# Sample attention: the mean-square chain moved to the head of each tick, with a third buffer for the roots

### Which function is being tuned?

```python
def rms_norm(x, g):
    xf = x.astype(jnp.float32)
    y = xf * lax.rsqrt(jnp.mean(xf * xf, axis=-1, keepdims=True) + EPS)
    return (y * g.astype(jnp.float32)).astype(x.dtype)
...
        ks = rms_norm(kv[..., 0, :], k_norm[1])
        vs = kv[..., 1, :]
...
        s2 = jnp.einsum('btghd,bgtnrd->bgthnr', q, ks).astype(f32)
        s2 = s2 - slopes[None, :, None, :, None, None] * dist.astype(f32)[:, :, :, None]
...
        p2 = masked_softmax(s2.reshape(b_, g_, tq, h_, n * r), ok[:, :, :, None].reshape(b_, g_, tq, 1, n * r))
        o_s = jnp.einsum('bgthnr,bgtnrd->btghd', p2.reshape(s2.shape).astype(vs.dtype), vs)
```

### What does the change do?

In each tick, `means` of chunk t+1 goes before `spreads` of chunk t-1 on TensorE. On ScalarE, Ln, Exp and Square of chunk t+1 go before the squares of chunk t+2. On VectorE, the two root operations of chunk t+1 go from the end of the tick to just behind the masking of chunk t-1, ahead of `vector_side` and of the copy of the turned probabilities. The inverse roots get three buffers in place of two, and ScalarE's wait for the spreading matmuls goes back three chunks in place of two.

```diff
-               ("impb", 72), ("bl0", 72), ("bl1", 72)]:
+               ("impb", 72), ("bl0", 72), ("bl1", 72), ("r2", P)]:
...
-    mean, inv, u = [w[f"m{k}"] for k in range(2)], [w[f"r{k}"] for k in range(2)], w["u"]
+    mean, inv, u = [w[f"m{k}"] for k in range(2)], [w[f"r{k}"] for k in range(3)], w["u"]
...
-            mm = pe.matmul(spread[:, P * a:P * (a + 1)], sel[:, a], inv[n % 2], start=True, stop=True)
+            mm = pe.matmul(spread[:, P * a:P * (a + 1)], sel[:, a], inv[n % 3], start=True, stop=True)
...
# VectorE, the same block taken from behind vector_side and the copy pt
+                if 0 <= t + 1 < last:
+                    n = t + 1
+                    m, r = mean[n % 2], inv[n % 3]
+                    v.wait_ge(*A.at(seg, f"rs{n}"))
+                    v.scalar_tensor_tensor(out=m, in0=meansq[:, 0:P], scalar=EPS, in1=u, op0=ALU.add,
+                                           op1=ALU.mult).then_inc(*V.step(f"u{n}"))
+                    v.wait_ge(*V.own())
+                    v.scalar_tensor_tensor(out=r, in0=m, scalar=3.0, in1=r, op0=ALU.subtract,
+                                           op1=ALU.mult).then_inc(*V.step(f"r{n}"))
                 vector_side(v, i, k)
...
# ScalarE, the same block taken from behind the squares of chunk t+2
+                if 0 <= t + 1 < last:
+                    n = t + 1
+                    r = inv[n % 3]
+                    act.wait_ge(*T.at(seg, f"ms{n}"))
+                    if n >= 3:
+                        act.wait_ge(*T.at(seg, f"rb{n - 3}"))
...
# TensorE
+                if 0 <= t + 1 < last:
+                    means(pe, t + 1)
                 if 0 <= t - 1 < last:
                     spreads(pe, t - 1)
-                if 0 <= t + 1 < last:
-                    means(pe, t + 1)
                 if 0 <= t < last:
                     scores(pe, t)
```

More of the change, by code:

```diff
@@ L2400, in _ @@
             for t, i, k in ticks():
+                if 0 <= t + 1 < last:
[4 more added lines that the diff above has]
+                        act.wait_ge(*T.at(seg, f"rb{n - 3}"))
+                    act.activation(r, meansq[:, 0:P], ACT.Ln, bias=c.c("eps")).then_inc(*A.step())
+                    act.wait_ge(*A.own())
+                    act.activation(r, r, ACT.Exp, scale=-0.5).then_inc(*A.step())
+                    act.wait_ge(*A.own())
+                    if n >= 1:
+                        act.wait_ge(*V.at(seg, f"u{n - 1}"))
+                    act.activation(u, r, ACT.Square).then_inc(*A.step(f"rs{n}"))
                 if 0 <= t + 2 < last:
@@ L2408, in _ @@
                                        *A.step(f"sq{n}"))
[L2409 to L2421, removed]
                 if 0 <= t - 4 < last:
```

### Where does the old version spend its time?

The page is one execution under the profiler, slowest core; times in us unless marked ns, Lnnn a source line. Parts: engine busy times, 40 slices in busy tenths (PEclk is TensorE's granted clock), DMA queues, the critical chain, the costliest instruction groups (busy, mean ns, idle before and its releaser), DMA issues. The chain is left out here.

```text
span 3259.8 us, 63325 instructions
## 1 busy us (share of the span) xinstructions
PE 2639.1 (81%) x25568; PEld 2040.4 (63%) x25568; DVE 1495.4 (46%) x2994; ACT 751.1 (23%) x1744; POOL 625.9 (19%) x408
## 2 busy tenths in 40 slices
PE   4999229995388997969799783789778888699988
PEld 2554119994168997964444362566555556599988
DVE  3112985554624664010233415555577771466600
ACT  0002103430011222110111101344555660222210
POOL 0000000010005664300000000333111110366531
PEclk8998559996598998989899885889899998899989
DMA  2110000001012222212588210000556651122231
GB/s 92 58 64 14 0 6 4 11 28 54 13 39 86 84 81 86 85 76 112 187 311 291 93 54 0 1 1 1 194 189 196 196 170 52 60 84 79 63 110 63
DMA packets 107834, 276.12 MB, mean 85 GB/s; under 512 B 13353, under 2 KB 14250, under 8 KB 105450
## 3 DMA queue, kind: packets, MB, share of 16 engines
q1 hardware_dynamic: 107626, 273.18, 25.0%
HBM read 264.42 MB, written 16.97 MB: 86 GB/s over the span
## 5 line engine op out<-in xcount | busy, mean ns | idle before, releaser
L327 PE MATMUL ps<-parts 128*128 128x288 f32 x6336 | 848.2, 296 | 84.8 <-POOL parts L301 84.8
L327 PEld LDWEIGHTS ps<-parts 128*128 128x128 f32 x6336 | 847.3, 189 | 85.5 <-issue 85.5
L301 POOL TENSOR_TENSOR parts<-kept,parts 128x1024 fp32r<-128x1024 f32 (+1 forms) x120 | 271.8, 2267 | 196.4 <-ACT parts L296 189.5
L306 POOL TENSOR_TENSOR parts<-kept 128x1024 fp32r<-128x1024 f32 x88 | 169.2, 1923 | 524.4 <-DMA kept<-in_wall 332.4
L532 PE MATMUL ps<-mix 128*128 128x512 f32 (+1 forms) x768 | 209.6, 436 | 27.8 <-DVE mix L462 27.8
L1551 PE MATMUL ps<-mix,kept 128*128 128x512 f32 (+1 forms) x544 | 227.7, 578 | 0.0
L1233 DVE TENSOR_TENSOR kept<-kept,ps 128x576 f32 x32 | 24.2, 755 | 422.1 <-PE ps L327 293.7
L532 PEld LDWEIGHTS ps<-mix 128*128 128x128 f32 x768 | 116.6, 192 | 120.9 <-issue 92.9
L1551 PEld LDWEIGHTS ps<-mix,kept 128*128 128x128 f32 x544 | 101.6, 195 | 119.6 <-issue 119.6
L1925 POOL TENSOR_SCALAR mix<-kept 128x896 f32<-128x896 f32 x16 | 40.4, 2523 | 641.2 <-SPq L1915 641.2
L1150 PE MATMUL ps<-kept,mix 128*128 128x288 f32 x512 | 128.6, 414 | 28.4 <-DMA mix<-in_wall 28.4
(11 more groups left out here) (397 smaller groups left out, 4701.9 us busy)
## 6 DMA issues: line engine op xcount, KB each, us to landing
mix<-in_cmp_pool SPq DMA_DIRECT2D x256, 256.0 KB, 4.9
mix<-in_slc_pool SPq DMA_DIRECT2D x192, 256.0 KB, 3.6
kept<-in_wall SPq DMA_DIRECT2D x88, 512.0 KB, 3.6
mix<-in_wall SPq DMA_DIRECT2D x48, 512.0 KB, 3.6
kept<-in_wdown SPq DMA_DIRECT2D x32, 704.0 KB, 4.0
kept<-in_slc_pool SPq DMA_DIRECT2D x64, 256.0 KB, 3.6
out_s_win<-in_state_win SPq DMA_DIRECT2D x1, 8064.0 KB
mix<-in_wkv SPq DMA_DIRECT2D x1, 6144.0 KB, 17.1
```

What stands on the lines that cost most here:

```text
L301: return e.tensor_tensor(low.bitcast(F32R), whole, high, ALU.subtract)
L306: e.tensor_tensor(high.bitcast(F32R), whole, c.c("one").to_broadcast([P, whole.shape[1]]), ALU.mult).then_inc(*steps.step())
L327: mm = pe.matmul(out, l[:, f, :].bitcast(F32R), m[:, first + f, a:b].bitcast(F32R), start=first + f == 0 and k == 0, stop=last and f == n ...
```

### How long did it take before?

| | |
|---|---|
| median of 3 runs | 3258.3 us |
| profiled execution | 3261.61 us, span 3259.8 us |
| PE busy | 2639.1 us, 81% |
| DVE busy | 1495.4 us, 46% |
| ACT busy | 751.1 us, 23% |
| sample attention, 2400 to 2500 us | PE 82.57, DVE 74.06, ACT 61.05 us busy |

### Faster or slower?

Change in run time: +2.1%.

The changed kernel took 3329.98 us (median of 4 runs, 3327.0 to 3331.37), the kernel before beside it 3262.07 us: 2.06% slower, ratio 1.0206 with a 95% interval of 1.0185 to 1.0228. The forecast was 3276 us, slower, with a range up to 3294.

The account below looks back on a forecast made before the run. It took sample attention as bound by TensorE waiting for VectorE, and VectorE where side work is long. +2.2 (loop) and +1.5 (probabilities), less 1 to 1.5, gave +2.3 x 8 = +18 us: 3276 us, 8 in 10 between 3252 and 3294.

Parts of the forecast that it names:

- A loop of 4.8 us, for +2.2 us: Sample attention: mean squares, spreading, copy and update close a loop of at least 4.8 us a tick; +2.2 us a sample.
- four or five ticks of 0.56 us: Ticks without side work, four or five in nine, go from 4.24 us to the loop's 4.8 us.
- Nothing is lost where VectorE is the bottleneck: Ticks with long VectorE side work: the same operations follow each other on VectorE in another order, no cost priced.
- +1.5 us at the compressed probabilities: Once a sample: probabilities come later by the update pair (0.6 us), mean squares stand before the next spreading (0.95 us).
- the 0.95 of the sum: Estimated time of the mean squares on TensorE, about 0.95 us, between 0.75 and 1.08.
- The 34.5 us wait of the mean squares goes, and 1 to 1.5 us are won back: TensorE's wait for the root update goes as it stands; stalls, low clock and value-product wait return 1 to 1.5 us a sample.
- +2.3 us a sample: Net of the loop, compressed probabilities and won-back time; over 8 samples +18 us.
- The other way that the forecast named: Loop stays hidden, 34.5 us won back, plus 1.2 x 8 at the probabilities: 3234 us; faster by over 0.3%: chance 0.16.

### Why was the prediction right in its sign and wrong in its size?

**The main cause.** The change made the kernel 2.06% slower (3262.07 to 3329.98 us) because TensorE now does the mean squares of chunk t+1 ahead of the spreading matmuls of chunk t-1. The mean squares wait for the root update of the tick before, and that update stands on VectorE behind the spread copy and two more operations, which wait for the spreading. So update, mean squares, spreading, copy, masking and the next update form a ring of 4.88 us a tick, where ticks without side work took 4.13 us. With TensorE's order alone put back the kernel took 3277.52 us, 1.0043 times the kernel before: 1.6 of the 2.1% are gone. With TensorE's new order alone it took 3371.58 us, 1.0331 times, slower than the whole change, since VectorE's side work is then inside the ring. In the changed kernel nearly half of this loss hangs on a second thing, VectorE's second root operation, which now meets GpSimd's mask add: with that operation alone put back behind the side work the kernel took 3298.99 us, 1.0112 times.

The terms of the forecast follow, each for one sample, which is nine ticks, k = 0 to 8; k = 1 waits for the compressed probabilities, k = 2 and 4 have VectorE's long side work, k = 7 and 8 have none.

**A loop of 4.8 us, for +2.2 us.** The loop was right, and with it the sign. It measured 4.88 us in the changed kernel and in each variant that kept TensorE's new order and the early update. Its terms held: mean squares 1.01 us (estimated at 0.95), spreading to copy 1.19, copy to end of update 2.54, handover 0.14. What it costs was sized a little low: it sets k = 3, 5, 7 and 8, and at full clock each went from 4.13 to 4.88 us, 3.0 us together. The forecast had four or five ticks of 0.56 us, from one tick of 4.24 us that is longer than its like.

**Nothing is lost where VectorE is the bottleneck, since the same operations follow each other on it in another order.** This is the step that failed. The operations are the same, but not their lengths: moved directly behind the masking, the second root operation runs beside GpSimd's mask add, which starts 0.10 us ahead of it, and takes 1.10 us and not 0.29. k = 2 and 4 lost 1.3 us. With this operation alone put back behind the side work they took 5.88 and 6.53 us, for 5.97 and 6.54 before: there nothing is lost, as forecast. And TensorE's low clock became more frequent in the ticks behind them (k = 3 and 5), where the ring now makes it dearer: 10 of 14 such ticks had it (8 of 14 before), and took 6.03 to 6.64 us where the ring takes 4.88. With the operation put back it was 1 of 14, and the whole kernel was 31 us of the 68 faster (3298.99 us, ratio 1.0112). That is still 40 us over the kernel before beside it, where the forecast had 18; the rest is in the other terms. The two mechanisms are no sum of independent parts: with VectorE's early root operations alone, the second one as long in 54 of 72 executions, the kernel took 3252.49 us, less than before. What the long operation costs in that order was not measured.

The trace before had the sign of it: the second root operation's median is 0.29 us and its maximum 1.10, and the scaling of the compressed probabilities (L2251), which then ran beside the mask add, took 1.22 us; after, it takes 0.35.

```profile
2511.34 1.22 DVE L2251 TENSOR_SCALAR mix<-mix 128x255 f32<-128x255 f32 x1
...
2511.37 1.04 POOL L2389 TENSOR_TENSOR mix<-mix 128x512 f32<-128x512 f32 x1 [4.71 <-DVE mix L2249]
```

The Trainium skill, "SBUF — State Buffer", section "Who interferes with whom", says that a VectorE instruction with two SBUF inputs contends with a GpSimd instruction that reads SBUF, that the ports they share are an exclusive lock, and that the order of issue decides which of the two blocks. The traces here agree: the second root operation has two SBUF inputs and starts behind the mask add; its 1.10 us are 0.94 us to the end of the mask add and some 0.16 behind it, and without mask adds it is 0.29 us in all 72 executions. The first root operation reads PSUM; in the kernel before 17 of its 72 executions began during a mask add, and none took over 0.29 us.

**+1.5 us at the compressed probabilities.** Mis-sized: k = 1 went from 8.02 to 10.80 us, +2.8, and the part that was left out is TensorE's clock. In the kernel before, three samples ran this tick at full clock in 7.35 us, and three at a mean granted clock of 0.81 in 8.82 to 8.91. In the kernel after no sample was above 0.84: three at 0.83 to 0.84 took 10.2 to 10.4 us, three at 0.70 to 0.71 11.2 to 11.7. (The first sample took 7.47 and 10.17.) At like clock the step is thus +1.4 us, as forecast; the rest is the clock, behind a stall of TensorE that grew from 2.73 to 3.68 us. In the sample at 2548 us the mean squares that now precede the spreading took 1.86 us, and not the 0.95 of the sum, which was taken from a stretch at full clock.

**Ticks that TensorE's work sets were counted as free.** k = 0 lost 0.54 us and k = 6 0.80. In both TensorE has no idle time, before and after (one k = 0 aside, behind which no next sample is prepared), so no ring sets them; at full clock k = 0 went from 5.64 to 6.16 us and k = 6 from 4.46 to 4.98 (the rest of k = 6 is a low clock in two of seven samples). Mean squares and raw scores had overlapped on TensorE, 1.48 us for both; with the spreading between them they took 1.01 and 1.00 us, which is this 0.52 us. With TensorE's order put back such a k = 0 took 5.64 us again. The Trainium skill, "TensorEngine Tiling (Array Packing)", section "Key Properties", says that different tiles can execute in parallel, and that a change of the tiling mode drains TensorE; both groups use tiles of 64 rows and 32 columns, and the spreading the whole array. The trace fits it, but no run parted the drain from the lost overlap.

**The 34.5 us wait of the mean squares goes, and 1 to 1.5 us are won back.** The wait came back as 37.9 us in 46 pieces, and nothing was won: the low clock in k = 3, 5 and 6 costs 1.2 us more than before. With the second root operation put back some 1.1 us did come, from k = 3 and 5 alone, which then had the low clock once and not eight times in 14 (0.2 us a sample over ticks at full clock, and not 1.3); so the size was right, and the long operation took it. ScalarE's new order, which the forecast did not price, puts 1.04 us of squares ahead of the copy that the value products wait for. In the changed kernel that is hidden (0.4 us of waits); with TensorE's order put back it was 49.5 us, and putting ScalarE's order back as well took the ratio from 1.0043 to 0.9981.

The sum was +2.3 us a sample, 18 us in all. Measured, it was +9.3 us, 68 us in all: 3.0 from the ring at full clock (k = 3, 5, 7, 8), 1.0 from the lost overlap (k = 0 and 6), 1.3 from k = 2 and 4, 2.8 at k = 1, and 1.2 from more and dearer low clock (k = 3, 5, 6). The other way that the forecast named, the loop hidden and 34.5 us won back, is out: the ring shows in k = 7 and 8 of every sample. What stays open is when the clock falls, since stalls of the same length are followed by either level, and how k = 1 would go at full clock, which no sample of the kernel after had.

### What carries over to other kernels?

Before work is moved ahead of other work in a software pipeline, follow its inputs once round through all engines and add up the ring; an operation that waits for the newest result belongs behind those whose inputs are already there. A wait that is seen behind long side work can be moved away on the engine that makes the result (here VectorE alone, 0.19% faster) without touching the order of the engine that waits. And an operation that is moved gets new neighbours: look on the other engines for what starts at the same moment, and in the views for a line whose maximum is far above its median.

### What did the runs show of the hardware that was not expected?

- A VectorE operation of 0.29 us with two SBUF inputs took 1.10 us beside a GpSimd add of 1.04 us, and one of 0.35 us with a single tensor input (L2251, SBUF to SBUF) took 1.22 us. The profile counts the blocked time as busy (the 0.8 us stand in the duration, not in a wait), so VectorE's busy time rose by 28.6 us with the same instructions.
- Leaving GpSimd's mask adds out took 17.5 us off the kernel before, where none of the listed waits is for them. The VectorE operations that had run beside them were 17.3 us shorter in all; how much of that lay on the path was not told apart.
- TensorE's granted clock was low behind all four stalls of 2.09 us in k = 3 of the changed kernel (the mean squares then took 1.32 to 1.87 us and not 1.08), and behind six of nine of 1.21 to 1.23 us in k = 3 and 5. Work that is itself in a ring pays for a low clock at once: 3.81 us from mean squares to copy, and not 2.21.
- Two groups of matmuls on tiles of 64 rows and 32 columns took 1.48 us next to each other, and 1.01 and 1.00 us with matmuls of the whole array between them.
